# q and k normalised and transposed between the matmuls of the last v chunk; two tiles moved in SBUF

## The diff under test

The squares of both token tiles get a buffer each, and squares, sums and powers come ahead of the work of ScalarE and VectorE on the last v chunk (chunk 5). TensorE does the transposes of token tile 0 after the second of the four parts of chunk 5, those of tile 1 after the third. The evictions of chunk 5 come after those of the transposes, and the scores no longer wait for them; the first transposes of the probabilities do. qT and kT lie in the last 8 KB a partition of ring slots 1 and 2, so the first expert whose slot is 4 is requested when the transposes and chunk 5 are done, and only slot 5 waits for the end of the value matmuls.

```diff
--- before.py
+++ after.py
@@ -331,13 +331,13 @@
 
         qk = at("qk", [P, TT, 2 * NH, HD], F32, A_HI)
         vt = at("vt", [P, TT, D], F32, A_HI + 16384)
-        sq = at("sq", [P, 2 * NH, HD], F32, A_XG)
+        sq = at("sq", [P, TT, 2 * NH, HD], F32, A_XG)
         qss = at("qss", [P, TT, 2 * NH], F32, A_W)
         qms = at("qms", [P, TT, 2 * NH], F32, A_W + 256)
         qrs = at("qrs", [P, TT, 2 * NH], F32, A_W + 512)
         qkw = at("qkw", [P, 2], F32, A_W + 1024)
-        qT = at("qT", [P, NH // 2, T], F32, A_XG + 16384)
-        kT = at("kT", [P, NH // 2, T], F32, A_XG + 24576)
+        qT = at("qT", [P, NH // 2, T], F32, A_R + 1 * RS * 4 + 16384)
+        kT = at("kT", [P, NH // 2, T], F32, A_R + 2 * RS * 4 + 16384)
         oT = at("oT", [P, NH // 2, T], F32, A_O)
         bias = at("bias", [P, NPR, NB_, P], F32, A_H)
         maskb = at("maskb", [P, NB_, BC, ROWS], F32, A_S)
@@ -521,7 +521,10 @@
                         if i == 0:
                             sp.wait_ge(S("x_ready"), 1)
                         else:
-                            sp.wait_ge(S("pv_done"), NPR)
+                            sp.wait_ge(S("k_T"), 2 * TT)
+                            sp.wait_ge(S("split_done"), 4 * dense.index(IT["qkv"][5]) + 4)
+                    if i == 1 and items[m0 + e][0] == 5:
+                        sp.wait_ge(S("pv_done"), NPR)
                     load_gate_up(m0 + e)
                     load_down(m0 + e, True)
                 for p in range(3, NP + 1):
@@ -965,24 +968,21 @@
                     ac.dma_start(qkw[64 * d:64 * d + 64, c:c + 1], I[nm][0].rearrange("(p a) -> p a", a=1))\
                         .then_inc(S("qkw_loaded"), 16)
             load_router(ac, 1)
-            for w in range(7):
-                if 0 < w < 6:
-                    dense_hi(IT["qkv"][w], 0, 4)
-                if w:
-                    v_ = w - 1
-                    ac.wait_ge(S("split_done"), 4 * dense.index(IT["qkv"][v_]) + 4)
-                    dst = qk[:, 0, 8 * v_:8 * v_ + 8, :].rearrange("p a d -> p (a d)") if v_ < 4 else \
-                        vt[:, 0, 512 * (v_ - 4):512 * (v_ - 4) + 512]
-                    ac.wait_ge(S("rstd_ready"), NI[3] + 1)
-                    ac.activation(dst, PS[:, 2 * (v_ % 2), :], ACT.Copy, scale=rstd[:, 0:1]).then_inc(S("qkv_a"), 1)
-                if w == 5:
-
+            def qkv_evict(v_):
+                ac.wait_ge(S("split_done"), 4 * dense.index(IT["qkv"][v_]) + 4)
+                dst = qk[:, 0, 8 * v_:8 * v_ + 8, :].rearrange("p a d -> p (a d)") if v_ < 4 else \
+                    vt[:, 0, 512 * (v_ - 4):512 * (v_ - 4) + 512]
+                ac.wait_ge(S("rstd_ready"), NI[3] + 1)
+                ac.activation(dst, PS[:, 2 * (v_ % 2), :], ACT.Copy, scale=rstd[:, 0:1]).then_inc(S("qkv_a"), 1)
+            for w in range(1, 6):
+                dense_hi(IT["qkv"][w], 0, 4)
+                qkv_evict(w - 1)
+                if w == 4:
+
+                    ac.wait_ge(S("qkv_d"), 4)
+                    ac.wait_ge(S("qkv_a"), 4)
                     for t in range(TT):
-                        ac.wait_ge(S("qkv_d"), 4)
-                        ac.wait_ge(S("qkv_a"), 4)
-                        if t:
-                            ac.wait_ge(S("qss_ready"), t)
-                        ac.activation(sq[:, :, :], qk[:, t], ACT.Square).then_inc(S("sq_ready"), 1)
+                        ac.activation(sq[:, t], qk[:, t], ACT.Square).then_inc(S("sq_ready"), 1)
             ac.wait_ge(S("qkw_loaded"), 64)
 
             link(ac.activation(qkw8[:, :], qkw[:, 0:1], ACT.Copy, scale=1 / math.sqrt(HD)))
@@ -992,6 +992,7 @@
                     ac.activation(qT[:, 4 * n:4 * n + 4, P * t:P * t + P],
                                   PS[:, 4 + n, :].rearrange("p (a t) -> p a t", a=4), ACT.Copy,
                                   scale=qkw8[:, 0:1]).then_inc(S("qT_ready"), 1)
+            qkv_evict(5)
             for a in range(NPR + 2):
                 if a < NPR:
 
@@ -1479,26 +1480,26 @@
                 ve.wait_ge(S("rstd_ready"), NI[3] + 1)
                 ts(dst, PS[:, n % 4, :], rstd[:, 1:2], None, ALU.mult).then_inc(S("qkv_d"), 1)
 
-            for w in range(6):
-                if w:
-                    dense_lo(IT["qkv"][w], 0, 4)
-                if w:
-                    qkv_evict(w - 1)
+            for w in range(1, 5):
+                dense_lo(IT["qkv"][w], 0, 4)
+                qkv_evict(w - 1)
             for t in range(TT):
                 ve.wait_ge(S("sq_ready"), t + 1)
-                ve.tensor_reduce(qss[:, t, :], sq[:, :, :], AX.X, ALU.add).then_inc(S("qss_ready"), 1)
+                ve.tensor_reduce(qss[:, t, :], sq[:, t], AX.X, ALU.add).then_inc(S("qss_ready"), 1)
                 ve.wait_ge(S("qss_ready"), t + 1)
                 ts(qms[:, t, :], qss[:, t, :], 1.0 / HD, EPS, ALU.mult, ALU.add).then_inc(S("qms_ready"), 1)
-            qkv_evict(5)
+            dense_lo(IT["qkv"][5], 0, 4)
             for t in range(TT):
                 ve.wait_ge(S("qrs_ready"), t + 1)
                 tt(qk[:, t], qk[:, t], bc(qrs[:, t, :], 2, HD), ALU.mult).then_inc(S("qkn_ready"), 1)
+            qkv_evict(4)
             ve.wait_ge(S("qkw_loaded"), 64)
             for t in range(TT):
                 for n in range(2):
                     ve.wait_ge(S("k_T"), 2 * t + n + 1)
                     ts(kT[:, 4 * n:4 * n + 4, P * t:P * t + P], PS[:, 6 + n, :].rearrange("p (a t) -> p a t", a=4),
                        qkw[:, 1:2], None, ALU.mult).then_inc(S("kT_ready"), 1)
+            qkv_evict(5)
 
             def scores(a):
                 b = a % 4
@@ -1979,12 +1980,8 @@
             dense_mm(IT["qkv"][0], 0, 0, 1)
             raw_T(1, 1)
             dense_mm(IT["qkv"][0], 0, 1, 4)
-            for w in range(1, 6):
-                if w >= 2:
-                    pe.wait_ge(S("qkv_a"), w - 1)
-                    pe.wait_ge(S("qkv_d"), w - 1)
-                dense_mm(IT["qkv"][w], 2 * (w % 2), 0, 4)
-            for t in range(TT):
+            def qk_T(t):
+
                 pe.wait_ge(S("qkn_ready"), t + 1)
                 for b, what in ((4, "q_T"), (6, "k_T")):
                     for n in range(2):
@@ -1995,10 +1992,22 @@
                             ins = pe.transpose(PS[:, b + n, P * a:P * a + P],
                                                qk[:, t, hd:hd + 2, :].rearrange("p a d -> p (a d)"), ident[:, :])
                         ins.then_inc(S(what), 1)
+
+            for w in range(1, 6):
+                if w >= 2:
+                    pe.wait_ge(S("qkv_a"), w - 1)
+                    pe.wait_ge(S("qkv_d"), w - 1)
+                if w < 5:
+                    dense_mm(IT["qkv"][w], 2 * (w % 2), 0, 4)
+            dense_mm(IT["qkv"][5], 2, 0, 2)
+            qk_T(0)
+            dense_mm(IT["qkv"][5], 2, 2, 3)
+            qk_T(1)
+            dense_mm(IT["qkv"][5], 2, 3, 4)
             pe.wait_ge(S("qT_ready"), 4)
             pe.wait_ge(S("kT_ready"), 4)
-            pe.wait_ge(S("qkv_a"), 6)
-            pe.wait_ge(S("qkv_d"), 6)
+            pe.wait_ge(S("qkv_a"), 5)
+            pe.wait_ge(S("qkv_d"), 5)
 
             def scores(a):
 
@@ -2013,6 +2022,9 @@
 
             def prob_T(a):
                 pe.wait_ge(S("prob_ready"), a + 1)
+                if a == 0:
+                    pe.wait_ge(S("qkv_a"), 6)
+                    pe.wait_ge(S("qkv_d"), 6)
                 if a >= 2:
                     pe.wait_ge(S("probT_ready"), a - 1)
                 for j in range(NB_):
```

## The program it belongs to

```python
qkv = (h @ w_qkv).reshape(bsz, seq, 3, N_HEADS, HEAD_DIM)      # 256 x 1024 by 1024 x 3072
q = _rmsnorm(qkv[:, :, 0], q_norm)                             # per head of 64
k = _rmsnorm(qkv[:, :, 1], k_norm)
v = qkv[:, :, 2]
...
s = jnp.einsum('bjqhd,brjchd->bhjqrc', q_blk, k_band) * scale  # 16 query columns see 4 rows x 32 columns
s = s + jnp.transpose(bias, (0, 2, 3, 1, 4))[None]
s = jnp.where(col_mask[None, None, :, :, None, :], s, MASK_VALUE)
prob = jax.nn.softmax(s.reshape(s.shape[:4] + (kh * COL_BAND,)), axis=-1)
...
o = jnp.einsum('bhjqrc,brjchd->bjqhd', prob, v_band)
...
return out @ w_o
```

## Baseline

| | before |
|---|---|
| time, median of 3 runs | 842.86 us (839.48 to 842.89) |
| the profiled execution | 839.04 us |
| its span | 837.3 us |
| TensorE busy | 750.0 us (90%) |
| VectorE busy | 377.8 us (45%) |
| ScalarE busy | 229.5 us (27%) |
| GpSimd busy | 189.8 us (23%) |
| DMA, mean over the span | 292 GB/s |
| TensorE busy, 480 to 500 us | 15.68 of 20 us, granted clock 0.91 |
| TensorE busy, 500 to 520 us | 14.46 of 20 us, granted clock 0.91 |
| chain that ended last | PE 81%, DVE 7%, issue 5%, ACT 3% |

### Profiler output for the unedited kernel

How to read it: one execution, slowest core, us unless ns; L and a number is a source line. 1 busy time by engine, 2 the same in 40 slices (tenths; PEclk the granted TensorE clock), 3 DMA queues, 4 the chain that set the end, 5 groups by cost and what they waited for, 6 DMA issues and landing times.

```text
span 837.3 us, 10837 instructions
## 1 busy us (share of the span) xinstructions
PE 750.0 (90%) x4121; PEld 413.0 (49%) x4121; DVE 377.8 (45%) x672; ACT 229.5 (27%) x416; POOL 189.8 (23%) x206
## 2 busy tenths in 40 slices
PE   2677879899999999889999977898999999989897
PEld 1555844643334333334778866456343343433366
DVE  6996842532222232213776968225332233222264
ACT  3323121431111110103675537143001111110163
POOL 5874420321111011000426560012210111100000
PEclk8598979999999999999999999999999999999999
DMA  7036061799999999999489572582899999999861
GB/s 227 1 58 203 2 237 70 282 413 412 412 413 413 412 416 411 413 415 370 175 253 280 206 287 66 205 286 113 306 412 413 412 413 413 412 416 411 344 228 50
DMA packets 79636, 244.48 MB, mean 292 GB/s; under 512 B 22080, under 2 KB 23120, under 8 KB 71008
## 3 DMA queue, kind: packets, MB, share of 16 engines
q1 hardware_dynamic: 75392, 240.24, 74.6%
q0 software_dynamic: 1408, 3.24, 1.8%
q10 hardware_dynamic: 2784, 0.30, 0.3%
HBM read 241.07 MB, written 1.64 MB: 290 GB/s over the span
## 4 chain that ended last, share of the span: by engine, by line
PE 81%; DVE 7%; issue 5%; ACT 3%; DMA 1%; POOL 1%; SPq 1%; ACTq 0%; DVEq 0%
PE PS L1833 27%; PE PS L1863 13%; PE PS L1579 11%; PE PS L1873 7%; PE PS L2053 3%; PE PS L1761 3%; PE PS L1703 2%; PE PS L1637 2%; PE PS L1802 2%; PE PS L1957 2%; PE PS L1844 1%; POOL qrs L717 1%; PE PS L1718 1%; ACT prob L1000 1%; PE PS L1663 1%
## 5 line engine op out<-in xcount | busy, mean ns | idle before, releaser
L1833 PE MATMUL PS<-ring,xe 128*64 128x512 f32 x1024 | 228.0, 594 | 17.4 <-issue 15.0
L1833 PEld LDWEIGHTS PS<-ring,xe 128*64 128x64 f32 x1024 | 76.9, 137 | 163.6 <-issue 163.6
L1863 PE MATMUL PS<-ring,actT 128*64 128x512 f32 x512 | 116.9, 598 | 1.7 <-DVE actT L1341 1.4
L632 POOL COPY xe<-xg 128x512 f32 x60 | 47.6, 793 | 296.8 <-PE PS L1833 276.3
L1355 DVE TENSOR_TENSOR olo<-PS,ohi 128x512 fp32r<-128x512 f32 x64 | 44.2, 691 | 123.3 <-ACT ohi L892 123.3
L1341 DVE COPY actT<-PS 128x256 f32<-128x256 f32 x32 | 13.6, 424 | 173.1 <-PE PS L1844 173.1
L892 ACT ACTIVATE ohi<-PS 128x512 fp32r<-128x512 f32 x64 | 38.2, 597 | 153.1 <-PE PS L1863 153.1
L1046 DVE SCALAR_TENSOR_TENSOR ringr<-ring,gT,dwh 128x512 fp32r<-128x512 f32 x80 | 63.6, 846 | 25.9 <-ACT dwh L763 24.6
L884 ACT ACTIVATE act<-PS 128x256 f32<-128x256 f32 x32 | 12.3, 383 | 223.8 <-PE PS L1833 223.8
L1863 PEld LDWEIGHTS PS<-ring,actT 128*64 128x64 f32 x512 | 34.7, 136 | 67.2 <-issue 67.2
L1579 PE MATMUL PS<-ringr,rawh 128*128 128x512 f32 x160 | 63.4, 396 | 0.8 <-DVE ringr L1046 0.8
(11 more groups left out here) (321 smaller groups left out, 970.6 us busy)
## 6 DMA issues: line engine op xcount, KB each, us to landing
ring<-in_moe_w_gate SPq DMA_DIRECT2D x128, 512.0 KB, 16.5
ring<-in_moe_w_up SPq DMA_DIRECT2D x128, 512.0 KB, 17.3
ring<-in_moe_w_down SPq DMA_DIRECT2D x64, 1024.0 KB, 17.4
ring<-in_nat_w_qkv SPq DMA_DIRECT2D x6, 2048.0 KB
ring<-in_ple_w_gate SPq DMA_DIRECT2D x4, 2048.0 KB
ring<-in_s_w_out SPq DMA_DIRECT2D x2, 2048.0 KB
ring<-in_nat_w_o SPq DMA_DIRECT2D x2, 2048.0 KB
ring<-in_s_w_in SPq DMA_DIRECT2D x1, 2048.0 KB
```

The source lines that it names most:

```text
L632: pool.tensor_copy(xe[:, e % 4, :, :], xg[:, :, bass.ds(first, CAP)]).then_inc(S("xe_ready"), 1)
L1833: ins = mm(PS[CAP * h_:CAP * h_ + CAP, 0, :].rearrange("p (u f) -> p u f", u=2), xe[:, (2 * p + h_) % 4, k, :], wv[h_][:, k], start=k == 0 ...
L1863: ins = mm(PS[CAP * h_:CAP * h_ + CAP, 2 + n, :], actT[:, k, CAP * h_:CAP * h_ + CAP], wd[h_][:, k, 512 * n:512 * n + 512], start=k == 0, ...
```

## On the chip

New time over old: 1.0065, so slower.

The changed kernel takes 845.12 us (median of 20 runs, 842.58 to 849.25), the kernel before 840.70 us in as many runs; the ratio is 1.0065 (95% interval 1.0048 to 1.0081; it is not the quotient of these two medians, which is 1.0053). It is slower, by about 0.65%.

The account below looks back on a forecast made before the run. TensorE's order of work, up to a hole, was taken as the bound: 5.7 us gained before the scores less 2 us given back is 3.7 us net off 842.86, so 839.2 us, between 836 and 843.

Parts of the forecast that it names:

- TensorE's wait ahead of the scores shrinks, and they start 5.7 us earlier: Between last v matmul and first score matmul: the 11.8 us hole becomes 6 us, scores start near 498.5 us.
- The last v chunk starts about 1 us late, the first transposes wait another 1 us: Before the scores: both sums delay VectorE's v share about 1 us; transposes wait 1 us for the first normalised half.
- Landing takes 7.5 us from an issue, so 2 us are given back: Before the first value matmul: v lands near 509, wanted at 507.7; two experts' weights share DMA engines; 2 us lost.
- The copy can't start before the last v eviction, now about 499.3 us instead of 498.7: At v's move into its second layout: the last v eviction sets the start, about 499.3 us instead of 498.7.
- The way to the other side, the weights holding v up by 10 us, at 847 us: At v's move: weights delay v 10 us instead of 2, time ends near 847 us; chance of slower 0.06.
- The experts asked for sooner bring nothing: At the earlier expert weight requests: no gain, since the next layer's matmuls begin long after the weights land.
- The later stages only shift: After the changed part of the kernel: later stages shift in time, with no gain or loss named.

## Review

### Why the prediction was wrong

It said 839.2 us, 3.7 us less than the 842.86 it started from, within 836 to 843; the kernel took 845.12 us, where the kernel before took 840.70, slower by the ratio 1.0065. **The main cause: the copy of v into its second layout, vb, issued now 1.4 us after the next expert's 3.1 MB of weights are requested, takes up to 15.6 us to land instead of 8.4, and TensorE waits 10.6 us for it ahead of the first value matmul.** With the weights requested only after v had landed, and nothing else changed in the new kernel, the DMAs landed in 3.4 to 4.6 us, the wait was gone and the kernel took 832.76 us, 0.9925 of the kernel before.

- *TensorE's wait ahead of the scores shrinks, and they start 5.7 us earlier:* right in its mechanism, too large in size. From the end of v chunk 4 to the first scores the trace shows 18.30 us instead of 22.60, 4.3 us less, and 17.50 with the weights held back, 5.1 us less. The sum had no term for the clock, which accounts for the difference: the first 24 matmuls of the last chunk took 7.33 us, where 24 at the rate of the next 12 (2.77 us) would take 5.5.
- *The last v chunk starts about 1 us late, the first transposes wait another 1 us:* TensorE waited 2.13 us ahead of the chunk and not at all ahead of the transposes. The sum of the two came out, by luck, as their places were wrong. ScalarE's squares waited 2.74 us for VectorE's eviction of the last k chunk, and VectorE's remainders came behind both sums, as the timeline of the kernel after shows:

```profile
477.18 0.74 DVE L1481 TENSOR_SCALAR qk<-PS,rstd 128x512 f32<-128x512 f32 x1
477.95 3.72 ACT L985 ACTIVATE sq<-qk 128x2048 f32<-128x2048 f32 x2 [2.74 <-DVE qk L1481]
...
482.31 2.28 DVE L1488 TENSOR_REDUCE qss<-sq 128x32 f32<-128x2048 f32 x1
...
484.72 2.07 DVE L1047 SCALAR_TENSOR_TENSOR ringr<-ring,gT,dwh 128x512 fp32r<-128x512 f32 x3
...
486.27 0.76 PE L1580 MATMUL PS<-ringr,rawh 128*128 128x512 f32 x1 [2.13 <-DVE ringr L1047]
```

  After this wait the first v matmul took 0.76 us, and the stretch up to the scores had a mean granted clock of 0.91, between the two levels of 1.2 and 2.4 GHz, where the run with the weights held back shows 1.00, all at 2.4 GHz. That goes with the difference between 18.30 and 17.50 us; why the clock fell in the one and not in the other, after a wait of 2.13 us in one and 2.21 us in the other, is open.
- *Landing takes 7.5 us from an issue, so 2 us are given back:* **this is the step that failed.** The term was named and its mechanism, that the weights and the copy share the DMA engines, was right, but it was sized at 2 us and the wait measured 10.6. The 7.5 us were taken as a property of the copy. They held for the traffic of the kernel before, where the second expert had been requested 6.3 us ahead of the copy: the first packet of v moved 3.8 us after the first issue, and only 0.20 MB of the weights moved after it. With the weights held back the copy took 3.7 us in the kernel before; with the second expert requested 1.4 us ahead of it and the third only later, it took 11.2 us in the median and 15.0 at most. There the first packet of v moved some 4.7 us after the first issue, and then the two moved nearly as many packets each, 301 of v and 314 of the weights in 10 us. The bytes would have told this beforehand: the trace of the kernel before has 2.86 MB in the 10.1 us from the copy's issue to its landing, and at that rate 1.05 MB of v and 3.1 MB of weights take 14.7 us, an estimate; they took 16.5.
- *The copy can't start before the last v eviction, now about 499.3 us instead of 498.7:* the 498.7 was misread. In the kernel before, the last eviction of v ended at 493.2 us, and the copy stood until 498.7 behind GpSimd's second power. Now the eviction does set its start: it ended 0.9 us after the first scores began, and the first issue came 1.5 us after them, where 0.8 was forecast.
- *The way to the other side, the weights holding v up by 10 us, at 847 us:* that is what came, and it was given a chance of 0.06 (slower). The 847 was worked out from 842.86 us; from the 840.70 of 20 runs the same sum gives 845.0. That it meets 845.12 so closely is partly luck, since the gain of 5.7 us that the sum takes off measured 4.3.
- *The experts asked for sooner bring nothing:* right. With the third expert requested as late as before, the rest of the change kept, the kernel took 844.81 us, 1.0071 of before, beside 1.0065.
- *The later stages only shift:* right. From the first matmul of w_o to the end it is 306.1 us before and 306.0 after.

The sum by the two traces is -4.3 us up to the scores and +10.7 us from there to w_o, +6.4 us; 0.65% of 840.7 us is 5.5 us (4.0 to 6.8 by the interval), and the medians lie 4.4 us apart.

That the two share the same engines agrees with the Trainium skill, "DMA: Bandwidth & Descriptors", section "Issuing engines are not separate DMA queues": DMAs of ScalarE, SyncE and GpSimd end on the same 16 DMA engines and interleave there, whoever issued them. This case's measure of it is taken with the third expert requested late: in the 10 us in which both moved packets steadily, the weights had 57% of the engines' time and v 35%, 92% together.

The Trainium skill, "SBUF — State Buffer", section "SBUF: two separate sides", offers a rival: a DMA issued from GpSimd needs GpSimd to write its descriptors, and some VectorE instructions lock GpSimd out of SBUF meanwhile. The runs speak against it as the cause here: GpSimd's four issues span 2.09 us in the kernel after and 2.08 us with the weights held back, beside the same VectorE instructions of the softmax, and the landing is 11.5 us in the one and 3.8 us in the other.

### What to carry to other kernels

Before moving work forward, look at what the earlier end releases: here the last chunk's end freed a ring slot, and a load of 3.1 MB that no matmul needed for 90 us (the first expert matmul starts at 593.3 us, and 593.3 - 502.6 = 90.7) left 1.4 us ahead of a 1.05 MB copy that was wanted 6.6 us after its issue (521.2 - 10.6 - 504.0). A landing time in a trace belongs to the traffic it was measured in; reckon again with the bytes that will be in flight after the change. And give the urgent transfer the engines by making the prefetch wait for its landing: here that turned a loss of 0.65% into a gain of 0.75%, and it was worth nothing in the kernel before (840.45 us), where nothing waited for the copy.

### What the runs showed of the hardware

The copy of v, 1.05 MB from SBUF to SBUF, took 3.7 us from issue to landing alone (median of its four DMAs), and 61% of the DMA engines' time in the 5.9 us of all four; this is the kernel before with the weights held back. Beside SyncE's weights it landed after up to 15.6 us, for two reasons. Its first packet moved late: 1.1 us after the first issue alone, some 4.7 us after it with one expert's weights in flight, 5.6 us in the changed kernel. And then the two queues moved nearly as many packets each: 314 of the weights (1.64 MB, 57% of the engines' time) and 301 of v (0.98 MB, 35%) in 10 us with the third expert requested late, 304 and 283 in 9 us in the changed kernel. Why the first packet came so late, no run here shows.

VectorE's remainder instruction, which reads two operands from SBUF, slowed down beside GpSimd's additions of the mask to the bias. The timeline of the kernel before:

```profile
455.74 1.41 DVE L1046 SCALAR_TENSOR_TENSOR ringr<-ring,gT,dwh 128x512 fp32r<-128x512 f32 x2 [1.25 <-ACT dwh L763]
458.43 8.11 POOL L713 TENSOR_TENSOR bias<-bias,maskb 128x512 f32<-128x512 f32 x5 [6.70 <-DMA bias<-ubias]
458.46 6.92 DVE L1046 SCALAR_TENSOR_TENSOR ringr<-ring,gT,dwh 128x512 fp32r<-128x512 f32 x4 [1.31 <-ACT dwh L763]
465.31 0.74 DVE L1480 TENSOR_SCALAR qk<-PS,rstd 128x512 f32<-128x512 f32 x1
```

Two take 1.41 us, 0.70 each, without GpSimd, and four take 6.92 us, 1.73 each, from the moment its additions start, which take 8.11 / 5 = 1.62 us each. The last k chunk's eviction, for which the squares waited in the kernel after, stands behind such instructions in VectorE's order; that it would have come sooner without the additions is argued from these rows and was not run. The slowdown agrees with the Trainium skill, "GPSIMD Engine Reference", section "8. Key points": GpSimd shares its SBUF interfaces with VectorE and contends with VectorE instructions that have two inputs in SBUF. The eviction at 465.31 us, whose tensor comes from PSUM, kept its time (0.74 us).
